# A seventeenth 1 MB panel slot in the weight stream behind the RWKV-7 solve (8 cores)

### What is the reference?

```python
proj = rms_norm(x, pre_mix_g) @ w_in            # q,k,v | r,k,v | low-rank w,a,g | two gates
A = sink_window_attention(q, k, v, sinks, rel_bias)
B = rwkv7_time_mix(...)                         # delta-rule state over chunks of 64 tokens
merged = gates[0] * (A @ w_branch[0]) + gates[1] * (B @ w_branch[1])
x = x + rms_norm(merged @ w_out, post_mix_g)
ff = square(relu(rms_norm(x, pre_ffn_g) @ w_ff_up)) @ w_ff_down   # 1024 -> 4096 -> 1024
return x + rms_norm(ff, post_ffn_g)
```

### What does the change do?

The second group of slots gets one more place, at 62 KB, between those at 50 and at 136. It covers the upper half of `RA3` and all of `hown`. The tail then has 17 slots; `n_inv` goes from 6 to 7, `n_state` from 12 to 13. Nothing else is edited.

```diff
-    wide_at = [160, 168], [42, 50, 136, 144], [70, 78, 86, 94, 118, 126], [102, 110, 152, 176]
+    wide_at = [160, 168], [42, 50, 62, 136, 144], [70, 78, 86, 94, 118, 126], [102, 110, 152, 176]
     tail = [at_kib(f"panel{k}", [PKT, T], k) for ks in wide_at for k in ks]
     n_ring, n_inv, n_state = (sum(len(ks) for ks in wide_at[:i]) for i in (1, 2, 3))
```

### Where does the old version spend its time?

How to read it: one execution, slowest core, us unless ns; L and a number is a source line. 1 busy time by engine, 2 the same in 40 slices (tenths; PEclk the granted TensorE clock), 3 DMA queues, 4 the chain that set the end, 5 groups by cost and what they waited for, 6 DMA issues and landing times.

```text
span 493.4 us, 9952 instructions; the slowest of 8 cores (481.5 to 493.4 us)
## 1 busy us (share of the span) xinstructions
PE 441.2 (89%) x4374; PEld 297.1 (60%) x4374; DVE 225.4 (46%) x361; ACT 152.3 (31%) x260; POOL 50.5 (10%) x94
## 2 busy tenths in 40 slices
PE   0498999989999989799999999999987959999994
PEld 0175777667685743488777767999964433444332
DVE  3768677557865899925423212244423150010003
ACT  4626444634541220500430112366520120120001
POOL 8211211001110011500000000011200000000000
PEclk9999999979999989969999968799985988988886
DMA  8836474231107077813562332930049999999960
GB/s 215 173 67 148 120 227 122 67 86 53 32 1 217 3 218 219 272 70 88 143 195 74 122 88 88 313 137 2 3 122 312 310 298 310 331 324 340 312 256 22
DMA packets 61242, 80.19 MB, mean 163 GB/s; under 512 B 7632, under 2 KB 29552, under 8 KB 61200
## 3 DMA queue, kind: packets, MB, share of 16 engines
q1 hardware_dynamic: 58272, 77.31, 51.9%
q10 hardware_dynamic: 2928, 2.26, 2.5%
HBM read 78.22 MB, written 1.05 MB: 161 GB/s over the span
## 4 chain that ended last, share of the span: by engine, by line
PE 74%; DVE 16%; ACT 4%; issue 3%; POOL 2%; DVEq 0%; ACTq 0%; POOLq 0%
PE PS L510 23%; PE PS L473 16%; PE PS L672 8%; PE PS L525 5%; DVE Tt L1291 3%; PE PS L813 3%; PE PS L824 3%; PE PS L760 2%; DVE PS L1319 2%; DVE stmp L1316 2%; PE PS L796 1%; PE PS L800 1%; PE PS L632 1%; PE PS L840 1%; PE PS L841 1%
## 5 line engine op out<-in xcount | busy, mean ns | idle before, releaser
L473 PE MATMUL PS<-r1h,whi 128*128 128x512 f32 x136 | 57.0, 419 | 9.5 <-DVE r1l L1188 5.0
L473 PE MATMUL PS<-r1l,whi 128*128 128x512 f32 x136 | 55.4, 407 | 0.0
L473 PE MATMUL PS<-r1h,wlo 128*128 128x512 f32 x136 | 55.3, 407 | 0.0
L510 PE MATMUL PS<-ring,hown 128*64 128x128 f32 (+3 forms) x252 | 48.2, 419 | 2.4 <-DMA ring<-w_in 2.3
L884 ACT ACTIVATE ytmp<-PS 128x512 f32<-128x512 f32 (+2 forms) x25 | 14.6, 584 | 109.6 <-PE PS L510 109.1
L473 PEld LDWEIGHTS PS<-r1h,whi 128*128 128x128 f32 x136 | 27.1, 199 | 24.2 <-issue 17.8
L510 PE MATMUL PS<-panel,hf 128*64 128x512 f32 x128 | 33.7, 677 | 1.7 <-issue 1.7
L510 PE MATMUL PS<-panel,f 128*64 128x512 f32 x128 | 34.3, 701 | 0.0
L525 PEld LDWEIGHTS PS<-fold,ytmp 128*128 128x128 f32 x176 | 24.7, 219 | 13.1 <-issue 10.8
L473 PEld LDWEIGHTS PS<-r1h,wlo 128*128 128x128 f32 x136 | 27.0, 198 | 6.1
L473 PEld LDWEIGHTS PS<-r1l,whi 128*128 128x128 f32 x136 | 27.1, 199 | 5.3
(11 more groups left out here) (235 smaller groups left out, 738.0 us busy)
## 6 DMA issues: line engine op xcount, KB each, us to landing
ring<-w_in SPq DMA_DIRECT2D x32, 512.0 KB, 5.5
panel<-w_up SPq DMA_DIRECT2D x16, 1024.0 KB, 19.0
panel<-w_down SPq DMA_DIRECT2D x16, 1024.0 KB, 16.7
raw<-w_in SPq DMA_DIRECT2D x17, 512.0 KB, 4.2
ring<-w_br SPq DMA_DIRECT2D x8, 512.0 KB, 4.1
panel<-w_br SPq DMA_DIRECT2D x4, 1024.0 KB, 8.6
panel<-w_out SPq DMA_DIRECT2D x4, 1024.0 KB, 13.3
xs<-xT SPq DMA_DIRECT2D x4, 512.0 KB, 7.4
```

The lines of the kernel that those rows point to most:

```text
L473: r = mm(bank(bank_), w[:, n % 2, kc, :], x[:, kc, :], start=(kc == 0 and k == 0), stop=(kc == KC - 1 and k == 2))
L510: r = mm(acc[rows, cs], lhs(kc), buf[:, i, cs], start=(kc < step), stop=(kc >= kcs - step and q1 == 4))
```

### What were the times without the change?

| | |
|---|---|
| median of 3 runs | 494.75 us (493.67, 494.75, 495.3) |
| the profiled execution's own time | 495.08 us |
| its span on the slowest core (core 1) | 493.4 us |
| spans of the 8 cores | 484.4, 493.4, 481.5, 487.8, 490.2, 485.5, 488.7, 482.5 us |
| PE (TensorE) busy, core 1 | 441.2 us (89%) |
| DVE, ACT, POOL busy, core 1 | 225.4, 152.3, 50.5 us |
| moved by DMA, core 1 | 80.19 MB, mean 163 GB/s |

### What did the forecast say?

DMA was taken to set the slowest core's end in most executions (chance 0.55): 494.75 us less 3.5 us for one panel out of the stream behind the scan, other terms 0, gave 491.3 us; range 490.2 to 495.2 us.

### Did it help?

The kernel now needs 0.67% less time.

| | before | changed |
|---|---|---|
| median of 5 runs | 494.0 us (493.35 to 495.3) | 491.11 us (489.76 to 491.88) |
| ratio | | 0.9933, 95% interval 0.9907 to 0.9959 |
| profiled execution | 495.08 us, slowest core 493.4 | 490.09 us, slowest core 488.1 |

The change makes the kernel 0.7% faster, 2.9 us by the medians and 3.3 us by the ratio. The interval shuts out "no change", but the gain is only about twice the 0.3% that the prediction took as the least that can be told. In some executions the cores of one die run at a lower granted clock and take longer; the ratios in this document leave those executions out, while the medians in microseconds are over all, so a ratio need not be the quotient of the two times beside it.

A forecast was written before the change was run, and what follows sets the result against it.

The forecast's parts named there:

- The queue is empty for 34.8 us: Before the scan's end on core 1: the queue lacks slots, so a seventh early panel costs 0, landing at about 330.3 us.
- -3.5 us of DMA time: Stream behind the scan: 33 panels instead of 34, so the last landing comes 3.5 us earlier.
- The term of 3.52 us: Cost of one panel in core 1's stream: 120.4 us divided by 34.25 panels, 3.52 us each.
- full throughout: Stream behind the scan: DMA was taken as full throughout, so one panel fewer shortens it by 3.5 us.
- The time of 491.3 us: Whole kernel: median of 494.75 us less 3.5 us, with DMA setting the slowest core's end in most executions.
- The ring of 17: Tail panels wait for matmuls 17 panels back; earlier issue into a full queue gains between 0 and 2.5 us, taken as 0.
- SP's waits: SP's rearranged semaphore waits around the scan's end cost 0, or 0.5 us if `xown` or `w_out` panels came late.
- The clock decides what the gain is worth at the end: End of the tail: at full clock all 3.5 us count; on a core at 0.81 the change is worth 0.
- rival A: Tail of the latest core: PE at 0.81 clock, not DMA, sets the end; 494.7 us, or between 491.3 and 494.7; chance 0.32.
- Rival B: Core 1's first `w_up` panels: clock falls to 0.81 at 410 us instead of 425.7, +3.4 us, 498.2 us; chance 0.08.
- Rival C: Stream behind the scan: something the seventh slot doesn't relieve, such as slot reuse, limits the queue; 494.7 us; chance 0.05.
- The numbers to look for: Changed profile: seven early panels, 33 later in about 117 us, core 4's `w_down` waits about 7 us, full-clock tail 129.5 us.

The follow-up runs named there:

- e1: Kernel before with a seventeenth slot at 62 KB placed in the group behind the scan's end, six panels still early: 496.27 us against 496.15, ratio 0.998.
- e2: Kernel before with 62 KB added to the early group and 176 KB taken from the last: seven early panels, 16 slots; ratio 0.992 to the kernel before.
- e5: Changed kernel with each `w_down` panel loading half of its columns, 8 MB left out: 484.54 us against 496.15 of the kernel before, ratio 0.9777.
- e6: Changed kernel with SP's wait for the scan's end and `xown` moved behind the scan group's six panels: 483.65 us against 492.07 before the change, ratio 0.9795.
- e7: e4 with SP's wait for the scan's end and `xown` moved behind the scan group's six panels: 481.63 us against 492.07 of the kernel before, ratio 0.9773.
- e4: Changed kernel with an eighth early panel at 102 KB, `SV0` and `UV0` moved away, 17 slots: 490.47 us against 496.15 of the kernel before, ratio 0.9879.
- e0: The changed kernel run again without edits on another chip: 490.92 us against 492.07 of the kernel before, ratio 0.9965.
- e3: 17 slots with only five early, 62 and 144 KB in the group that waits for the scan's end: ratio 1.0071 to the kernel before.

### Why was the prediction right, and the step that was weighted wrongly?

**The queue is empty for 34.8 us because slots are missing, and a panel put there costs 0.** Held. The seventh panel lands at 328.9 us on core 6; 330.3 was expected for core 1, whose burst began 1.6 us later.

**-3.5 us of DMA time.** Held, a little smaller: 3.5 us by the tails, 3.3 us by the ratio, 2.9 us by the medians, and 3.2 us by the stream itself (120.8 to 117.6 us from `xown` to the last landing, as means over the cores). The dose carries it, though its steps come from three chips: with 5, 6, 7 and 8 early panels the ratio falls from 1.0071 over 1 and 0.9933 to 0.9879, about 0.64 points a panel over the three steps ((1.0071 - 0.9879) / 3), or 3.2 us; the tails give (134.0 - 125.3) / 3 = 2.9 us, and so do the streams, (123.5 - 114.8) / 3. The term of 3.52 us was a whole stream divided by its panels, 14.2 us from the last issue to its landing included; what one panel more or less changes is less. Nor is DMA "full throughout": the share of 0.89 from 426 us on is 1.0 to 472 us, and 0.75 and 0.07 in the two stretches of 6 us behind, as the last panels land.

**The time of 491.3 us.** That it lies 0.2 us from the measured 491.11 is partly luck. It is 494.75 - 3.5; with two more executions the median before became 494.0, and the medians then differ by 2.9. The two misses cancel.

**The ring of 17 is worth 0.** Held (e1), and the early panel alone makes the gain (e2).

**SP's waits cost 0.** Nothing speaks against it: `xown` goes out at the scan's end as before, and `w_out` panels are not waited for in the tail. It wasn't isolated.

**The clock decides what the gain is worth at the end.** This is the step that was given too much weight, with a chance of 0.32 for rival A out of two cores of one execution. Of the 72 core traces in the nine profiles after the first, none shows 0.81, also where PE is never short of a panel (e5, e6, e7). In 430 to 450 us of the changed kernel all eight cores are busy for 20.00 us at 1.00, here core 1 and core 6, one of each die (compare):

```profile
430.00:450.00 20.00, 20.00 (x104) 8.21 (x102) 1.39 (x2) 2.39 (x4) 0.00 (x0) 1.00 1.00 321
...
430.00:450.00 20.00, 20.00 (x106) 8.55 (x104) 1.39 (x2) 2.99 (x5) 0.00 (x0) 1.00 1.01 319
```

But ten profiles are a small part of the executions, and every execution has a mean clock for each core. The first profile has 0.928 and 0.906 on cores 0 and 1; in no other profile are both cores of a neighbouring pair (0 and 1, 2 and 3, and so on) below 0.93. Taken over the executions whose cores are on record, such a pair is there in 6 of 41 of the kernel before and in 4 of 17 of the changed kernel. The latest core belongs to it in 2 of the 41 and in 3 of the 17 (492.08, 501.17 and 513.89 us). So the case that rival A describes is likely to occur, in a minority of executions, and the medians don't follow it. "Likely", since a mean says neither the level nor when the clock fell; only the first profile shows both.

The Trainium skill (TensorE: Matmul & The Clock Gate, Part 1) has a limiter that takes a whole die. The first profile shows two cores of a die at 0.81 and two at 1.00. In three other executions, none of them profiled, the means of all four cores of a die are low: 0.833 to 0.859 on die 0 in one of e2 (523.42 us), 0.845 to 0.898 on die 1 in one of e4 (518.86 us), and 0.847 to 0.898 on die 1 in one of e0 (513.89 us). So runs here show a low clock on two cores of a die and low means on a whole die; the level behind those means isn't on record.

**Rival B** (an earlier fall of the clock) is in no profile and not in the medians. In the executions of 501.17 and 513.89 us of the changed kernel the low cores have means of 0.847 to 0.898, below the 0.906 that core 1 had from its fall at 425.7 us, so the clock must have been low for longer there. That the seventh panel brought this isn't shown: e3, with five early panels, has an execution of 515.45 us with 0.866 and 0.870. **Rival C** is refuted by e1 and e3.

**The numbers to look for.** Panels: as said (7, then 33). Stream: 117 us expected, 117.6 as a mean over the cores (115.7 to 120.1). Tail of a full-clock core: 129.5 expected, 128.1 as a mean over all eight cores; core 4's own fell from 133.1 to 126.9. Core 4's waits for `w_down`: from 10.2 to 7 expected, 4.7 measured; over cores they run from 4.1 to 7.8 us, where those at full clock had 7.4 to 10.2, so one core's number says little.

What the prediction didn't look at is where the rest of the wait went. It priced one more panel in the hole and left the hole itself. SP's wait for the scan's end stands ahead of six panels whose memory is free some 12 us (`bk`, four panels) and 7 us (`vb`, two) earlier: on core 4 before, those transposes end at 344.8 and 350.2 us, and `xown` is issued at 357.1 us. Against the changed kernel on the same chip, moving it brought 1.7 points of ratio (0.9965 to 0.9795), where the slot had brought 0.35 to 0.8 (e0 and e2).

### What carries over to other kernels?

When a stream of weights is the bound, count the bytes behind the last point at which its queue stood still; a slot is worth its transfer time only if it is filled in the hole, and depth in a queue that is already full is worth nothing. Then ask what the queue waits for at its restart: in an in-order queue, one late wait at the front holds back every panel whose memory is free already. And bound the whole by a kernel with fewer bytes before spending steps on it: here the floor of the tail was 11 us down, and two edits reached it. With PE as the bound, its clock is no longer covered by waits for DMA: in e6 a low clock on two cores cost 9 us in two of six executions.

### What did the runs show that was not expected?

Two of eight cores, both of die 0, ran at 0.81 of the clock from 425.5 and 425.7 us on in the first profile, and none of 72 core traces did so later, of this kernel and its variants. The mean clocks of all executions whose cores are on record suggest that this is no rarity: 20 of 111 have a neighbouring pair of cores with both means below 0.93. What brings it on stays open. So does whether it grows more frequent as PE gets denser: 6 of 41 of the kernel before, 4 of 17 of the changed one, 3 of 12 of e6 and e7, but 4 of 12 of e3, which waits most for DMA.

The end of the scan differs between the cores of one execution by 7 us (351.8 to 359.1 us in the changed kernel) to 14 us (351.2 to 365.2 us in e0), though they execute the same instructions: the stretches at 1.2 GHz before 340 us last from 3.4 to 17.1 us in these traces and come at different times. With the tail brought down to PE's own time, this scatter and the low clock of single pairs are the largest things left in the slowest core's time.
